# The dt projection as eight more columns of the first half of the value products, in a layer step on eight cores

## The edit

- The separate dt weight (`wd2`), its chunks, their evacuation and their transposes go. The weight items of the first value half get 8 columns more for each slice of the contraction, filled from the dt weight, so that a unit of this half has matmuls of 264 columns and leaves dt for its 128 tokens in the last eight.
- The nine units of the first value half move ahead of the second key pair. ScalarE copies out the dt columns with the values; the dt chain of VectorE and ScalarE follows the nine units.
- Nine value units remain behind the sums of the scan: five ahead of its products (it was seven), one between these and the part from the state (it was two), one between this and the scores of head 0 (it was six), one before and one behind the turn of the output. The statistic of the gated output moves from ahead of the scores of head 1 to behind them.
- The value tile becomes two tiles, one for each half, and its store four transfers instead of two. The split of the memory input moves in ScalarE's and VectorE's order, between the scores of heads 0 and 1.

```diff
-I_X, I_K, I_V, I_MK, I_MV, I_D = 0, 6, 10, 14, 22, 30
+I_X, I_K, I_VA, I_KB, I_VB, I_MK, I_MV, I_D = 0, 6, 8, 10, 12, 14, 22, 30
+VC = 256 + 8
...
+        def with_dt(t, n):
+            w = g(t)[:].rearrange("p (k c) -> p k c", c=VC)
+            return w[:, :, 0:256], w[:, :, 256:VC], g("wdr")[:, 4 * (n - I_VA):4 * (n - I_VA) + 4, :]
...
+            if I_VA <= n < I_KB:
+                v, d, w = with_dt(f"wh{hl_slot(n)}", n)
+                act_f(d, w, ACT.Copy)
+                act_f(v, raw(n).rearrange("p (k c) -> p k c", c=256), ACT.Copy).then_inc(w_hi, 1)
...
-        TM = [(I_V + 2 * jj, jj, t) for jj in range(2) for t in ((6, 7, 8, 0, 1, 2, 3, 4, 5), range(NT))[jj]]
-        TM_S = len(TM) - 3
-        TMB = [(2, 5 if i < TM_S else 3)[i % 2] for i in range(len(TM))]
+        TM = [(n, jj, t) for jj, n in enumerate((I_VA, I_VB)) for t in (6, 7, 8, 0, 1, 2, 3, 4, 5)]
+        TM_S = len(TM) - 2
+        TMB = [6 + i % 2 if i < NT else (5 if i < TM_S else 3, 2)[i % 2] for i in range(len(TM))]
...
             stat(2)
-            dt_chunk(0)
-            dt_chunk(1)
             proj(2, 0)
-            dt_chunk(2)
-            proj(2, 1)
-
-            pe.wait_ge(d_cp, 3)
+
+            pe.wait_ge(x_rs, 4)
             pe.wait_ge(ld["small"], SMALL)
             for t in range(NT):
-                tr(B[6][:, 16 * t:16 * t + 16], g("dtf")[0:16, win(t)], ident[0:16, 0:16])
-                m = tr(B[6][:, 256 + 8 * t:264 + 8 * t], g("rs")[0:8, win(t)], ident[0:8, 0:8])
+                m = tr(B[6][:, 8 * t:8 * t + 8], g("rs")[0:8, win(t)], ident[0:8, 0:8])
             m.then_inc(d_tr, 1)
+            proj(2, 1)
...
             item(7, 5)
-            for j, c in last_pair:
-                proj(j, c)
...
+            for i in range(NT):
+                tm_unit(i)
+            for j, c in last_pair:
+                proj(j, c)
...
             ssd_sums()
-            for i in range(len(TM)):
+            for i in range(NT, len(TM)):
                 tm_unit(i)
-                if i == 6:
+                if i == NT + 4:
                     ssd_products()
-                if i == 8:
+                if i == NT + 5:
                     ssd_from_state()
-                if i == 12:
+                if i == TM_S:
                     y_turn()
-                if i == TM_S:
-                    y_stat()
                 if i == TM_S - 1:
                     pe.wait_ge(s_yd, 2)
...
                     scores(0)
 
             scores(1)
+            y_stat()
             probs_turn(0)
...
+                if not jj:
+                    act_f(g("dts")[:, SH * t:SH * t + SH, 0], B[TMB[i]][:, 256:VC], ACT.Copy, scale=g("rtk")[:, t:t + 1])
+                act_f(g(f"V{jj}")[:, t, :], B[TMB[i]][:, 0:256], ACT.Copy, scale=g("rtk")[:, t:t + 1]).then_inc(tm_ev, 1)
...
             for i in range(6):
                 key_rope(i)
-                if i:
+                if i not in (0, 3):
                     key_second(i - 1)
                 key_first(i)
-                if i in (3, 4):
-                    low(I_V + i - 3)
+                if i == 2:
+                    key_second(2)
+                    low(I_KB)
+                    low(I_KB + 1)
+                    dt_bias()
+                    dt_chain()
+                    low(I_VB)
+                    low(I_VB + 1)
             key_second(5)
```

More of the change, by code:

```diff
@@ L68, in raw_slot @@
 def raw_slot(n):
-    return (0, 1, 2, 3, 4, RAWX)[n % 6] if n < I_MK else (n - I_V - 2) % N_RAW
+    return (0, 1, 2, 3, 4, RAWX)[n % 6] if n < I_MK else (n - I_VB) % N_RAW
 def hl_slot(n):
@@ L131, in build @@
                           ("xdd", [P, 512], F32), ("cbm", [P, 2, P], F32), ("Es_", [P, SH, DS], F32)],
+                         [("past_tok", [P, NT * 768], F32), ("rt1", [P, 4, CWMAX], F32)],
                          [("Y", [P, KT, NO], F32), ("past_QX", [P, KT, NO], F32), ("mhi", [P, KT, MEM], F32R),
@@ L140, in build @@
                          slots(0, S_KT)))
-        T.update(overlay([("V", [P, NT, 512], F32)],
+        T.update(overlay([("V1", [P, NT, 256], F32), ("V0", [P, NT, 256], F32)],
                          [("sq1", [P, KT, CWMAX], F32)], [("XO", [P, KT, CB], F32)],
@@ L146, in build @@
                           ("past_XC", [P, SEQ], F32), ("rtq", [P, 4, NO], F32)],
-                         [("rt0", [P, 4, CWMAX], F32), ("rt1", [P, 4, CWMAX], F32)],
+                         [("rt0", [P, 4, CWMAX], F32)],
                          [(x, [P, KT, NO], F32) for x in ("Hres", "MG", "SQ", "HG")]))
-        T.update(overlay([(f"w{a}{i}", [P, WI], F32R) for i in range(HL) for a in "hl"], slots(R_W, S_W)))
+        T.update(overlay([(f"w{a}{i}", [P, WI if i > 1 else 4 * VC], F32R) for i in (2, 3, 0, 1) for a in "hl"], slots(R_W, S_W)))
         T.update(overlay([("rs", [P, W], F32)], [("ST", [P, 512], F32), ("h0t", [P, 512], F32)]))
-        T.update(overlay([("xdts", [P, 512], F32), ("xdds", [P, 512], F32), ("am", [P, 64], F32)], [("dtf", [P, W], F32)]))
+        T.update(overlay([("xdts", [P, 512], F32), ("xdds", [P, 512], F32), ("am", [P, 64], F32)], [("dts", [P, NT * SH, 6], F32)]))
         T.update(overlay([("rc", [P, W], F32), ("rsn", [P, W], F32)],
@@ L154, in build @@
                          [("rstd", [P, NO], F32), ("rs2", [P, NO], F32)]))
-        T.update(overlay([("Q", [P, 4, NO], F32)], [("dts", [P, NT * SH, 6], F32)]))
+        T["Q"] = sb("Q", [P, 4, NO])
         for i in range(N_RAW):
@@ L168, in build @@
         T["E00"], T["E10"] = T[f"raw{RAWX}"], T["E"][:].rearrange("p h l -> p (h l)")
-        T["wd2"] = sb("wd2", [P, KT, 2 * SH], F32R)
         T["mL"] = sb("mL", [P, P], BF16)
         T["mR"] = sb("mR", [P, SEQ], BF16)
-        D_SLOT = [R_W + 4, R_W + 5, 2, 3, 0, 1, 2, 3, 0, 1]
+        D_SLOT = [R_W, R_W + 1, 2, 3, 0, 1, 2, 3, 0, 1]
         g = T.__getitem__
@@ L194, in build @@
         dp_mm, dp_ev, dp_conv, dp_silu = (sem("direct_" + n) for n in ("mm", "evac", "conv", "silu"))
-        wd_h, wd_l = sem("wdt_high"), sem("wdt_low")
-        d_mm, d_cp, d_tr, d_raw, d_act, d_ok, d_lam = (sem("dt_" + n) for n in ("mm", "evac", "turned", "raw", "act", "ready", "lambda"))
+        d_tr, d_raw, d_act, d_ok, d_lam = (sem("dt_" + n) for n in ("turned", "raw", "act", "ready", "lambda"))
         pj_mm, pj_ev, rp_add = sem("proj_mm"), sem("proj_evac"), sem("rope_added")
@@ L240, in used @@
         def used(n):
-            if n < I_V:
+            if n < I_VA or I_KB <= n < I_VB:
                 return pj_mm, pj_no[n, 2]
             if n < I_MK:
-                return tm_mm, NT * ((n - I_V) // 2 + 1)
+                return tm_mm, (NT if n < I_VB else 2 * NT)
             if n < I_D:
@@ L268, in weight_high @@
                 act.wait_ge(*used(b))
-            act_f(wh(n)[:], raw(n), ACT.Copy).then_inc(w_hi, 1)
+            if I_VA <= n < I_KB:
+                v, d, w = with_dt(f"wh{hl_slot(n)}", n)
+                act_f(d, w, ACT.Copy)
+                act_f(v, raw(n).rearrange("p (k c) -> p k c", c=256), ACT.Copy).then_inc(w_hi, 1)
+            else:
+                act_f(wh(n)[:, 0:WI], raw(n), ACT.Copy).then_inc(w_hi, 1)
         def weight_low(eng, n):
@@ L273, in weight_low @@
             f = TT if low_on_dve(n) else PTT
-            f(wl(n)[:], raw(n), wh(n)[:].bitcast(F32), ALU.subtract).then_inc(lo_no[n][0], 1)
+            if I_VA <= n < I_KB:
+                (v, d, w), (vh, dh, _) = with_dt(f"wl{hl_slot(n)}", n), with_dt(f"wh{hl_slot(n)}", n)
+                f(d, w, dh.bitcast(F32), ALU.subtract)
+                f(v, raw(n).rearrange("p (k c) -> p k c", c=256), vh.bitcast(F32), ALU.subtract).then_inc(lo_no[n][0], 1)
+            else:
+                f(wl(n)[:, 0:WI], raw(n), wh(n)[:, 0:WI].bitcast(F32), ALU.subtract).then_inc(lo_no[n][0], 1)
         def tok(t):
@@ L287, in bc @@
             return ap.broadcast_to(shape)
-        ev_order = [(j, c) for j in range(I_V) for c in range(3)]
-        last_pair = [(j, c) for c in range(3) for j in (I_V - 2, I_V - 1)]
-        pj_order = [(0, 0), (1, 0), (0, 1), (1, 1), (0, 2), (1, 2)] + ev_order[6:-6] + last_pair
+        ev_order = [(j, c) for j in range(I_VA) for c in range(3)]
+        last_pair = [(j, c) for c in range(3) for j in (I_KB, I_KB + 1)]
+        pj_order = [(0, 0), (1, 0), (0, 1), (1, 1), (0, 2), (1, 2)] + ev_order[6:] + last_pair
         pj_no = {u: i + 1 for i, u in enumerate(pj_order)}
@@ L297, in evacuated @@
         def evacuated(j, c):
-            return 3 * j + c + 1 if j < I_K else 3 * I_K + 6 * ((j - I_K) // 2) + 2 * (c + 1)
+            return 3 * j + c + 1 if j < I_K else 3 * I_K + 6 * (j >= I_KB) + 2 * (c + 1)
         def bank_free(j, c):
-            return evacuated(j - 2, c) if j >= 2 else 0
+            return evacuated(j - (4 if j >= I_KB else 2), c) if j >= 2 else 0
         D_BANK = [6, 7] * (N_D // 2)
-        TM = [(I_V + 2 * jj, jj, t) for jj in range(2) for t in ((6, 7, 8, 0, 1, 2, 3, 4, 5), range(NT))[jj]]
-        TM_S = len(TM) - 3
```

(143 more changed lines are left out.)

## The computation

```python
hn = rms_norm(x, g_pre_mix)
z, xbc, dt_raw, q, k, v = jnp.split(hn @ w_in, IN_SPLITS, axis=-1)   # 512 | 1024 | 8 | 512 | 512 | 512
xbc, conv_new = causal_conv(conv_buf, xbc, conv_w, conv_b)
xbc = jax.nn.silu(xbc.astype(f32))
dt = jax.nn.softplus(dt_raw.astype(f32) + dt_bias.astype(f32))
a = -jnp.exp(a_log.astype(f32))
y, ssm_new = ssd_scan(xh, dt, a, ...)            # needs dt for every token
...
k = rope(k.reshape(bsz, l, ATT_HEADS, 2, ATT_HEAD_DIM), posf)
o = diff_attention(q, k_all, v_all, pos, kpos, lam)
mix = jnp.concatenate([y_ssd, y_att], axis=-1) @ w_out
...                                              # cross-attention into 256 memory tokens, SwiGLU of 2,816
```

## The kernel as it stood

| | |
|---|---|
| time, median of 3 runs | 513.0 us (512.43 to 513.63) |
| the profiled execution | 514.72 us; span of its slowest core 512.9 us |
| spans of the eight cores | 509.5 to 512.9 us |
| granted TensorE clock of the cores | 0.988 to 0.999 |
| PE busy | 492.0 us (96% of the span) |
| DVE, ACT, POOL busy | 222.1, 153.1, 54.5 us |
| chain that ended last | PE 91%, DMA 4%, DVE 3%, ACT 1%, issue 1% |

### One profiled run, no edit

The page is one execution under the profiler, slowest core; times in us unless marked ns, Lnnn a source line. Parts: engine busy times, 40 slices in busy tenths (PEclk is TensorE's granted clock), DMA queues, the critical chain, the costliest instruction groups (busy, mean ns, idle before and its releaser), DMA issues.

```text
span 512.9 us, 8749 instructions; the slowest of 8 cores (509.5 to 512.9 us)
## 1 busy us (share of the span) xinstructions
PE 492.0 (96%) x3724; PEld 472.0 (92%) x3724; DVE 222.1 (43%) x515; ACT 153.1 (30%) x293; POOL 54.5 (11%) x41
## 2 busy tenths in 40 slices
PE   2899999999999999999999999998999999999995
PEld 2798999999999998988889999997989999999994
DVE  2697966665489890434552013333342112111003
ACT  1894565033210220245545341213112000001001
POOL 0000000000000000311846450201020000000000
PEclk9799999999999999999999999999989999999999
DMA  8982353520070032120838492599999999993001
GB/s 193 322 262 67 102 127 85 155 91 1 18 208 1 27 88 77 30 95 3 276 110 253 125 271 105 133 316 334 293 338 340 322 309 341 343 304 117 1 1 46
DMA packets 25750, 84.99 MB, mean 166 GB/s; under 512 B 3296, under 2 KB 6112, under 8 KB 25072
## 3 DMA queue, kind: packets, MB, share of 16 engines
q1 hardware_dynamic: 25712, 84.44, 52.6%
HBM read 80.61 MB, written 3.83 MB: 165 GB/s over the span
## 4 chain that ended last, share of the span: by engine, by line
PE 91%; DMA 4%; DVE 3%; ACT 1%; issue 1%; SPq 0%; ACTq 0%
PE bank L1080 17%; PE bank L573 13%; PE bank L574 13%; PE bank L575 13%; PE bank L963 9%; PE bank L1096 8%; PE bank L597 3%; DMA X<-in_xT 2%; DMA raw<-in_wall 2%; PE bank L815 1%; PE bank L662 1%; PE bank L836 1%; PE bank L761 1%; PE bank L612 1%; PE bank L649 1%; PE bank L830 1%
## 5 line engine op out<-in xcount | busy, mean ns | idle before, releaser
L573 PE MATMUL bank<-N,wh 128*128 128x348 f32 (+1 forms) x232 | 76.6, 330 | 0.0
L574 PE MATMUL bank<-N,wh 128*128 128x348 f32 (+1 forms) x232 | 74.6, 322 | 0.0
L575 PE MATMUL bank<-N,wl 128*128 128x348 f32 (+1 forms) x232 | 74.6, 322 | 0.0
L1080 PE MATMUL bank<-Y,s 128*128 128x144 f32 x560 | 68.9, 286 | 0.0
L1080 PEld LDWEIGHTS bank<-Y,s 128*128 128x128 f32 x560 | 68.7, 190 | 0.0
L963 PE MATMUL bank<-Y,s 128*128 128x144 f32 x368 | 46.3, 286 | 0.5 <-ACT Y L1425 0.5
L963 PEld LDWEIGHTS bank<-Y,s 128*128 128x128 f32 x368 | 45.7, 190 | 0.8 <-issue 0.7
L269 ACT ACTIVATE wh<-raw 128x1024 fp32r<-128x1024 f32 x30 | 31.3, 1054 | 50.2 <-PE bank L575 29.3
L573 PEld LDWEIGHTS bank<-N,wh 128*128 128x128 f32 x232 | 43.9, 189 | 0.6
L574 PEld LDWEIGHTS bank<-N,wh 128*128 128x128 f32 x232 | 43.9, 189 | 0.2
L575 PEld LDWEIGHTS bank<-N,wl 128*128 128x128 f32 x232 | 43.8, 189 | 0.0
(11 more groups left out here) (353 smaller groups left out, 829.8 us busy)
## 6 DMA issues: line engine op xcount, KB each, us to landing
s<-in_wall SPq DMA_DIRECT2D x85, 512.0 KB, 18.0
raw<-in_wall SPq DMA_DIRECT2D x45, 512.0 KB, 10.2
X<-in_xT SPq DMA_DIRECT2D x2, 696.0 KB, 12.6
X<-in_xT SPq DMA_DIRECT2D x1, 1392.0 KB, 17.6
mr<-in_memT SPq DMA_DIRECT2D x1, 1024.0 KB, 7.7
mraw<-in_memT SPq DMA_DIRECT2D x2, 512.0 KB, 6.1
out_mk<-mk SPq DMA_DIRECT2D x1, 1024.0 KB, 7.9
ck<-in_cmk SPq DMA_DIRECT2D x1, 1024.0 KB, 12.6
```

The costliest lines, as they stand in the source:

```text
L573: mm(out, ah, bh, start=(i == 0), stop=False)
L574: mm(out, ah, bl, start=False, stop=False)
L575: m = mm(out, al, bh, start=False, stop=(i == last))
L1080: m = mm(B[2 * (f % 4) + q][:, 0:NO], late(n)[:, ck(k)], Y[:, k, :], start=(k == 0), stop=(k == KT - 1))
```

## Expected

TensorE was taken to bound this part: gross gain 7.5 us, less 4.6 us of new waits, net 2.9 us faster, so 510.1 us, range 507.0 to 512.6.

## Measured

Slower: a run takes 1.1% more time than it did.

The changed kernel takes 518.5 us (median of 4, 517.97 to 519.82) against 513.0 us; ratio 1.0111, 95% interval 1.0088 to 1.0134. The forecast was 510.1 us, faster. The profiled execution took 518.18 us, the span of its slowest core is 516.4 us. One later run of the changed kernel, at 587.4 us, fell into a slower state of the chip, in which the four cores of one die show a granted clock of 0.82 to 0.87, and it is left out of the times given here.

What follows compares the result with a forecast made beforehand.

Steps and rivals of the forecast that it cites:

- TensorE bounds this part: From first to last projection the chain of waits was said to stay on TensorE, with almost no idle time.
- the separate dt product: Three dt chunks on TensorE, 5.01 + 2.48 = 7.5 us, claimed to lie straight on the path and be removed.
- transposes and changes of kind of matmul: On TensorE, nine of eighteen small transposes and two changes of kind of matmul go, estimated at 0.7 us.
- wider matmuls: In TensorE's value units, eight columns more in 216 matmuls were to add 0.7 us in all.
- The two durations that were used: TensorE's dt matmul of 348 columns, 0.157 us, and value matmul of 256, 0.118 us, giving 0.43 ns a column.
- the wait ahead of the products: Before the scan's products, TensorE waits 2.1 us for VectorE's preparation, with five value units there instead of seven.
- the wait ahead of the scores: After the product with the state, VectorE needs 4.1 us; one 2.84 us value unit covers it, leaving 1.4 us.
- the sum of the waits: TensorE's three new waits behind the scan's sums were put at 4.6 us together.
- the wait ahead of the turn of probabilities: The gated output's statistic now stands right before the first turn, baring ScalarE's two root steps, about 1.1 us.
- a wait costs its own length: For TensorE's new waits, the forecast subtracted only their lengths, 4.6 us in sum, with no term for the clock.
- the strongest way to a slower kernel: Late dt chain on VectorE pushes the second key pair's rotation some 4 us behind TensorE: 514.5 us; slower, chance 0.07.

## Looking back

### Why the prediction was wrong: the waits were found, what they set off was not

**The main cause.** The change gives TensorE fewer value units (24 matmuls each, 2.84 us) to run while VectorE prepares the scan's operands and its raw output, and it puts a statistic right ahead of the turn that needs it, so TensorE stands still three times (2.4, 4.4 and 1.2 us in the slowest core's profile, none of them before). The 4.4 us would have been 1.5 us without a second effect: the same edit lets GpSimd's subtractions run beside VectorE's additions, one of which took 2.90 us for 0.69. TensorE's granted clock falls behind the 4.4 us wait on every core and behind the 2.4 us wait on some. From the sums of the scan to the second turn of probabilities this costs 10.7 to 12.7 us in the medians of two profiles: 7.6 us of waits and the rest of low clock. The part ahead of the sums gained only 6.5 us. Delaying GpSimd's subtractions until VectorE had finished the raw output took the changed kernel from 519.7 to 514.2 us, on a chip where the kernel before took 513.9 us; leaving out most of one scaling in VectorE's preparation as well took it to 511.15 us.

**That TensorE bounds this part and the separate dt product, 7.5 us, lies straight on its path: right.** The product is gone, and no other engine's work took its place there but for 0.4 us (below).

**That the part ahead of the sums gains 7.5 us net (7.5 us of dt product and 0.7 us of transposes and changes of kind of matmul off, 0.7 us of wider matmuls on): mis-sized, 6.5 us.** The eight more columns cost 0.85 us: a value unit of 264 columns comes every 2.93 us, one of 256 every 2.84 us, nine times. (The two durations that were used give 0.42 ns a column, not 0.43, and 0.7 us either way.) The eighteen small transposes took 1.23 us before, the nine that are left take 0.65 us, so 0.6 us of the 0.7 came. TensorE waits 0.4 us for ScalarE's copy of turned columns ahead of the gate products on every core of the first profile, up to 1.3 us on some of the second; before, five of the eight cores had no such wait and the others 0.2 to 0.5 us. That this comes of the dt product no longer covering VectorE's and ScalarE's work there is likely, and not shown. The terms give 7.5 + 0.6 - 0.85 - 0.4 = 6.85 us; the cause of the 0.35 us that are missing stays open.

**That the wait ahead of the products would be 2.1 us: right, 2.4 us.** VectorE ends its preparation 21.5 us after the start of the sums, as before, and two value units fewer stand in between.

**That the wait ahead of the scores would be 1.4 us: wrong, 4.4 us. This is the first step that failed.** The six operations of VectorE were costed by the rows of before (0.69 us each, 4.1 us in all), where GpSimd's subtractions began only behind them. (4.1 less the 2.84 us of a value unit is 1.3 us, not the 1.4 us put down, which would make the sum of the waits 4.5 us.) The change brings ScalarE's high parts of the memory weights forward by moving them ahead of the copy of the state, and that frees GpSimd's subtractions: they started 0.04 us ahead of VectorE's addition `yo + xtok`, which then took 2.90 us instead of 0.69, and its twin 1.40 us instead of 0.68. With GpSimd held back they took 0.69 and 0.68 us again and the wait was 1.5 us, about the size forecast. Only the additions with both inputs in SBUF were slowed; the two operations with one input in a bank that ran between them, beside GpSimd's second subtraction, took 0.69 and 0.67 us. The Trainium skill's page "SBUF — State Buffer", section "Who interferes with whom", says: "A DVE instruction with two SBUF inputs contends with a GpSimd instruction that reads SBUF". It calls the port pair that the two share an exclusive lock, for which "Issue order, not op shape, decides who blocks". By that rule, the trace agrees: GpSimd's first subtraction ran from 223.78 to 226.16, and the addition, begun at 223.82, ended at 226.72; the second ran from 226.12 to 228.91, and the second addition, begun at 228.06, ended at 229.46. Each addition ended some 0.55 us behind the subtraction that had started ahead of it.

**That the wait ahead of the turn of probabilities would be 1.1 us: right, 1.2 us.**

**That a wait costs its own length: wrong, and the second step that failed.** The prediction summed waits and left the clock alone. After 2.4 us of standing still the products took 7.97 us instead of 6.04 in the slowest core (granted clock 0.79 over 8 us); after 4.4 us the scores took 4.65 instead of 2.36 us (0.50, the lower level of 1.2 GHz). With the same waits filled by idle matmuls the clock was 1.00, the products took 6.07 us, and the time fell by 3.2 us, from 519.7 to 516.5 us, though nothing arrived earlier. Between the cores the low clock cost 2.5 to 5.2 us. The Trainium skill's page "TensorE: Matmul & The Clock Gate", section "What's actually happening", says: "the default state is throttled, and activity releases the throttle". The trace agrees, with 0.50 behind the gap of 4.4 us and 1.00 where the gap was filled.

**That the strongest way to a slower kernel was VectorE's dt chain, now behind nine value units, pushing the rotation of the second key pair some 4 us behind TensorE: wrong.** The rotation did start late, at 173.77, behind the end of its first chunk; but VectorE had caught up by the second chunk, for which it waited 1.83 us, and its work on the last chunk, at 185.88, began as TensorE ended that chunk at 185.87. The preparation of the scan ended no later after the sums than before. The kernel came out slower by a way that the prediction did not name.

**The sum.** Forecast: 7.5 us gained, 4.6 us lost in waits, nothing in clock, so 2.9 us faster. Measured: 6.5 gained (6.1 in the second profile), 7.6 lost in waits, 3.1 to 5.1 more in low clock by the medians of the two profiles; 5.5 us slower by the times.

### What to carry to other kernels

When a change takes covering work out from between a producer and the bound engine, the price is the wait and also what the wait does to the clock behind it; look at each new gap of TensorE, and at the duration of the first matmuls after it. A helper's duration from the profile before holds only while its neighbours stay where they were: for each operation that the new path will wait for, ask which engine now runs beside it, and which queue moved earlier in the same edit. A helper's early job that nobody waits for yet (here GpSimd's) is worth holding back until the critical one is through.

### What the runs showed of the hardware that was not expected

- A gap of 2.4 us was followed by a low clock on some cores and not on others of the same execution: two of eight and six of eight in the two profiles of the changed kernel, three of eight with GpSimd held back (66.7 to 66.8 us from the sums to the second turn of probabilities on these, 65.1 us on the five others). Behind a gap of 4.4 us it fell on all eight cores, twice; behind one of 1.5 us on none, in the two kernels that had it.
- VectorE's addition on 128 x 512 numbers went from 0.69 to 2.90 us beside GpSimd, on every core, while the two operations with one input in a bank that followed it, equally beside GpSimd, took 0.69 and 0.67 us.
- Late in the kernel a single core at times loses 1.4 to 1.5 us, in the kernel before too: in three of the six profiles one core had a clock of 0.83 over ten microseconds between 365 and 385 us, and each time it was the slowest core of the profile. As it is the slowest core that counts, such a core hides part of a gain.
